# Turning a gated sum in parts, and building the split entry of a feed-forward with GpSimd

## The edit

In the mixer, the first half of the sum's columns is turned right after block 10, the second half's tokens t = 0 inside block 11 and t = 1 inside block 12; each part is rounded and subtracted by itself, and VectorE makes half of block 12's lo weights between the two sums of block 11. At the feed-forward entries of the second stack, VectorE's full copy goes; GpSimd writes hi minus shift into `xT`, and VectorE computes lo as turned x times scale minus that, straight from PSUM.

```diff
+            def less_bias(t, gain):                      # GpSimd
+                bias = gain[1]
+                toks = slice(t * P, (t + 1) * P)
+                for h in range(2):
+                    pool.wait_ge(x_rounded, 16 * (3 * DEPTH - 1 + n.less) + 8 * t + 4 * h + 4)
+                    nc.gpsimd.tensor_tensor(xT[:, BC * h:BC * (h + 1), toks], x_hi_parts[h][:, :, toks],
+                                            bias[:, BC * h:BC * (h + 1)].unsqueeze(2).broadcast_to([P, BC, P]),
+                                            ALU.subtract).then_inc(x_less, 1)
...
             def inverse_rms_of_halves(gain=None):        # GpSimd
                 for t in range(NT):
+                    if t > 0 and gain is not None:
+                        less_bias(0, gain)
                     n.sq += 1
                     pool.wait_ge(nm_sq, n.sq)
...
+                if gain is not None:
+                    less_bias(1, gain)
...
+            def turn_half_of_y(t):                       # TensorE
+                ps, done, copied, seen = ((turn_ps, tr_even, ev_even, n.even), (aux_ps, tr_odd, ev_odd, n.odd))[t]
+                pe.wait_ge(ln_ev, 2 * n.y_lin - 1 + t)
+                pe.wait_ge(copied, seen)
+                for c in range(BC):
+                    last = nc.tensor.transpose(ps[:, c * P:(c + 1) * P], tok[:, t, (BC + c) * P:(BC + c + 1) * P],
+                                               ident[:, :])
...
-                        split_linear(l, b + 1, (o_hi[i], o_lo[i]), ready(f"o{i}", 2 if i == 2 else 1), BC)
-                pe.wait_ge(y_ready, l + 1)
-                turn(KC)
+                        if b == 10:
+                            turn(BC)
+                            n.y_lin = n.lin + 1
+                        split_linear(l, b + 1, (o_hi[i], o_lo[i]), ready(f"o{i}", 2 if i == 2 else 1), BC,
+                                     (lambda: turn_half_of_y(0)) if b == 10 else None)
...
-                split_linear(l, 12, (xg_hi, x_lo), ready("y", 4), KC)
+                split_linear(l, 12, (xg_hi, x_lo), here, KC, between=lambda: turn_half_of_y(1), late=ready("y", 4))
...
                     act.wait_ge(x_turned, n.turned)      # ScalarE, round_x
-                    if bias is not None and h == 1:
-                        n.full += 1
-                        act.wait_ge(x_full, n.full)
...
+                    if b == 10:                          # ScalarE, hybrid
+                        round_y(range(2))
                     if b:
                         round_block(l, b + 2)
...
+                round_y(range(2, 4))
                 round_block(l, 13)
...
+            def rest_of_x(t, gain):                      # VectorE
...
+                    v.wait_ge(x_less, n.less)
+                    for c in range(BC):
+                        k = BC * h + c
+                        last = V.scalar_tensor_tensor(rounded(x_lo[:, k, toks]), down_ps[2 * t + h][:, c * P:(c + 1) * P],
+                                                      gain[0][:, k:k + 1], xT[:, k, toks], ALU.mult, ALU.subtract)
+                    last.then_inc(x_split, 1)
...
+                            if t == 0 and b == 10:       # VectorE, hybrid, ahead of block 11's sums
+                                rest_of_y(l, 0)
+                                rest_of_y(l, 1)
                             v.wait_ge(proj_done, 2 * n.load + 1 + t)
...
+                            if t == 0 and b == 10:
+                                rest_of_block(l, 12, [0])
+                                rest_of_y(l, 2)
...
-                for g in range(4):
-                    if g == 2:
-                        rest_of_block(l, 12)
...
+                rest_of_block(l, 12, [1])
+                rest_of_y(l, 3)
                 rest_of_block(l, 13)
```

More of the change, by code:

```diff
@@ L136, in __init__ @@
         self.hidden = 0
+        self.y_lin = 0
         self.firsts = 0
@@ L141, in __init__ @@
         self.rounded = 0
-        self.full = 0
+        self.less = 0
         self.x = 0
@@ L450, in program @@
         hid_first, first_bank, mix_half = sem("hid_first"), sem("first_bank"), sem("mix_half")
-        x_turned, x_full, x_rounded = sem("x_turned"), sem("x_full"), sem("x_rounded")
+        x_turned, x_less, x_rounded = sem("x_turned"), sem("x_less"), sem("x_rounded")
         ff_half = sem("ff_half")
@@ L502, in program @@
         low_d, low_s = sem("low_d"), sem("low_s")
-        y_ready = sem("y_ready")
         hy_hi, hy_lo, hy_read = sem("hybrid_hi"), sem("hybrid_lo"), sem("hybrid_rest_read")
@@ L533, in shift_places, with y_group, y_turned @@
             return [(0, rw_xwa), (1, rw_xg1)] if half == 0 else [(0, rw_xg2)]
+        def y_group(x, g):
+            return x[:, 2 * g:2 * g + 2, :] if g < 2 else x[:, BC:KC, (g - 2) * P:(g - 1) * P]
+        def y_turned(ps, g):
+            return ps[:, :].rearrange("p (c s) -> p c s", c=2 if g < 2 else BC)
         def gained(k):
@@ L619, in inverse_rms_rows, with inverse_rms_of_halves @@
                     inverse_rms_row(t)
-            def inverse_rms_of_halves():
+            def inverse_rms_of_halves(gain=None):
                 for t in range(NT):
+                    if t > 0 and gain is not None:
+                        less_bias(0, gain)
                     n.sq += 1
@@ L639, in inverse_rms @@
                 nc.gpsimd.tensor_tensor(rstd[:, 0:b], rstd[:, 0:b], minus_half[:, 0:b], ALU.pow).then_inc(rstd_ready, 1)
+            def less_bias(t, gain):
[6 more added lines that the diff above has]
+                                            ALU.subtract).then_inc(x_less, 1)
+                if t == NT - 1:
+                    n.less += 1
             def mod_load(k):
@@ L703, in _ @@
                         inverse_rms_row(t)
+                        less_bias(t, modulated(0, 0))
                 else:
-                    inverse_rms_of_halves()
+                    inverse_rms_of_halves(modulated(l, 0))
                 inverse_rms_of_halves()
@@ L723, in _ @@
                 power(DK_C, EPS).then_inc(*hg_rs.next("rs"))
-                inverse_rms_of_halves()
+                inverse_rms_of_halves(modulated(l, 2))
         @block.sync
@@ L1842, in first_gate_rows, with split_linear @@
                     last.then_inc(proj_done, 1)
-            def split_linear(l, b, x, w_x, kc, mid=None):
+            def turn_half_of_y(t):
[5 more added lines that the diff above has]
+                                               ident[:, :])
+                last.then_inc(done, 1)
+                if t == 0:
+                    n.even += 1
+                else:
+                    n.odd += 1
+            def split_linear(l, b, x, w_x, kc, mid=None, between=None, late=None):
                 w = Step(n.load)
@@ L1860, in products @@
                             pe.wait_ge(*w_x[of_x][c // (kc // len(w_x[of_x]))])
+                        arrivals = {(0, 0): 0, (0, 2): 1, (0, BC): 2, (1, BC): 3}
+                        first_use = (of_x, of_w) == (("lo", "hi") if of_x == "lo" else ("hi", "lo" if t else "hi"))
+                        if late is not None and first_use and (t, c) in arrivals:
+                            pe.wait_ge(*late[of_x][arrivals[t, c]])
                         last = nc.tensor.matmul(proj_ps[t][:, :], rounded(x_of[of_x][:, c, t * P:(t + 1) * P]),
@@ L1868, in split_linear @@
                 products(0, "lo", "hi", False, False)
+                if between is not None:
+                    between()
                 products(0, "hi", "lo", False, True).then_inc(proj_done, 1)
@@ L1963, in hybrid @@
                             turn(BC, W_C)
-                        split_linear(l, b + 1, (o_hi[i], o_lo[i]), ready(f"o{i}", 2 if i == 2 else 1), BC)
-                pe.wait_ge(y_ready, l + 1)
-                turn(KC)
+                        if b == 10:
[3 more added lines that the diff above has]
+                                     (lambda: turn_half_of_y(0)) if b == 10 else None)
                 n.hidden += 1
-                split_linear(l, 12, (xg_hi, x_lo), ready("y", 4), KC)
-                split_linear(l, 13, (xg_hi, x_lo), ready("y", 4), KC, lambda: turn_x(0, True))
+                here = {"hi": None, "lo": None}
+                split_linear(l, 12, (xg_hi, x_lo), here, KC, between=lambda: turn_half_of_y(1), late=ready("y", 4))
+                split_linear(l, 13, (xg_hi, x_lo), here, KC, lambda: turn_x(0, True))
             def turn_vectors():
@@ L2524, in hgrn, with round_y @@
                 nc.scalar.activation(first_gate, first_gate, ACT.Sigmoid).then_inc(first_gate_ready, 1)
+            def round_y(groups):
+                for g in groups:
+                    ps, done, seen = ((turn_ps, tr_even, n.even), (aux_ps, tr_odd, n.odd))[g % 2]
+                    act.wait_ge(done, seen + 1 + g // 2)
+                    nc.scalar.copy(rounded(y_group(xg_hi, g)), y_turned(ps, g)).then_inc(*parts_hi.next("y"))
             def hybrid(l):
@@ L2691, in take_mix, with take_x @@
```

(46 more changed lines are left out.)

## The program it belongs to

```python
def modulate(n, shift, scale):
    return n * (1.0 + scale) + shift

def second_block(...):
    for l in range(2):
        ...                                         # m: nine rows of scales, shifts and gates
        u = modulate(rms_norm_2(h, norm_w[l, 0]), m[0], m[1])
        h = h + 0.5 * m[2] * swiglu_2(u, ...)       # feed-forward entry
        u = modulate(rms_norm_2(h, norm_w[l, 1]), m[3], m[4])
        h = h + m[5] * hybrid_mixer(u, ...)
        u = modulate(rms_norm_2(h, norm_w[l, 2]), m[6], m[7])
        h = h + 0.5 * m[8] * swiglu_2(u, ...)       # feed-forward entry

def hybrid_mixer(u, ...):
    ...
    g_a, g_b, g_c = jnp.split(jax.nn.sigmoid(pg), 3, axis=-1)
    return (g_a * y_a + g_b * y_b + g_c * y_c) @ w_out    # the gated sum, and its product
```

## Baseline

| | value |
|---|---|
| time, median of 3 | 3654.26 us |
| profiled execution, its own time | 3647.83 us |
| its span | 3646.1 us |
| TensorE matmul busy | 3565.8 us (98%) |
| VectorE busy | 2194.0 us (60%) |
| ScalarE busy | 1532.0 us (42%) |
| GpSimd busy | 1052.7 us (29%) |
| mean granted TensorE clock | 0.997 |

### One profiled run, no edit

The page is one execution under the profiler, slowest core; times in us unless marked ns, Lnnn a source line. Parts: engine busy times, 40 slices in busy tenths (PEclk is TensorE's granted clock), DMA queues, the critical chain, the costliest instruction groups (busy, mean ns, idle before and its releaser), DMA issues.

```text
span 3646.1 us, 49897 instructions
## 1 busy us (share of the span) xinstructions
PE 3565.8 (98%) x19351; PEld 2880.6 (79%) x19351; DVE 2194.0 (60%) x2469; ACT 1532.0 (42%) x2049; POOL 1052.7 (29%) x567
## 2 busy tenths in 40 slices
PE   8999999999999999999999999999999999999999
PEld 6887888887888778888878787777788786787787
DVE  5666767666667367676667554456564645547654
ACT  4465444454444254444743442323443432233443
POOL 6800847503838107575038100011000000010000
PEclk9999999999999999999999999999999999999999
DMA  7745767555767247676467454321555554312463
GB/s 267 243 142 179 239 215 248 188 164 199 253 202 256 101 161 249 204 254 206 133 204 254 147 186 136 116 102 59 185 186 188 169 184 124 116 59 104 175 203 131
DMA packets 494731, 649.95 MB, mean 178 GB/s; under 512 B 17276, under 2 KB 394643, under 8 KB 494547
## 3 DMA queue, kind: packets, MB, share of 16 engines
q1 hardware_dynamic: 473508, 569.62, 47.3%
q0 software_dynamic: 19584, 75.50, 5.9%
q10 hardware_dynamic: 1454, 2.29, 0.2%
HBM read 646.29 MB, written 1.05 MB: 178 GB/s over the span
## 4 chain that ended last, share of the span: by engine, by line
issue 57%; POOLq 20%; PE 13%; POOL 7%; DMA 0%; DVE 0%; ACT 0%; SPq 0%; ACTq 0%; DVEq 0%
POOLq L658 8%; POOLq L660 6%; POOLq L662 6%; PE bank L1580 4%; PE bank L1022 3%; POOL mod_zone L665 3%; POOL modrow L665 2%; PE bank L992 2%; POOL modrow L647 1%; POOL mod_zone L647 1%; PE bank L999 1%; PE bank L1001 1%; PE bank L1000 1%; PE bank L1777 0%; POOL heads_rs L690 0%
## 5 line engine op out<-in xcount | busy, mean ns | idle before, releaser
L2666 DVE TENSOR_TENSOR wproj_lo<-wproj,wproj_hi 128x2048 fp32r<-128x2048 f32 x252 | 764.5, 3038 | 129.0 <-ACT wproj_hi L2070 129.0
L1022 PE MATMUL bank<-wproj_lo,x_hi 128*128 128x512 f32 x2112 | 537.9, 397 | 0.6 <-ACT x_hi L2061 0.6
L1022 PE MATMUL bank<-wproj_hi,x_hi 128*128 128x512 f32 x2112 | 531.4, 393 | 5.9 <-DVE arena L2800 2.4
L1022 PE MATMUL bank<-wproj_hi,x_lo 128*128 128x512 f32 x2112 | 523.7, 390 | 0.9 <-DVE x_lo L2738 0.9
L2119 ACT CAST actT_hi<-bank 128x512 fp32r<-128x512 f32 x132 | 77.5, 587 | 1046.8 <-PE bank L1050 1046.8
L1022 PEld LDWEIGHTS bank<-wproj_hi,x_hi 128*128 128x128 f32 x2112 | 396.9, 189 | 96.1 <-issue 7.5
L2070 ACT CAST wproj_hi<-wproj 128x2048 fp32r<-128x2048 f32 x252 | 470.7, 1914 | 4.5 <-DMA wproj<-in_ffn_w_gate_up 4.2
L1022 PEld LDWEIGHTS bank<-wproj_hi,x_lo 128*128 128x128 f32 x2112 | 396.7, 188 | 83.4 <-DVE x_lo L2738 1.3
L1022 PEld LDWEIGHTS bank<-wproj_lo,x_hi 128*128 128x128 f32 x2112 | 387.9, 188 | 79.5 <-ACT x_hi L2061 3.4
L2810 DVE TENSOR_TENSOR actT_lo<-bank,actT_hi 128x512 fp32r<-128x512 f32 x132 | 91.3, 691 | 570.6 <-ACT actT_hi L2119 570.6
L999 PE MATMUL bank<-wdown_hi,actT_lo 128*128 128x512 f32 x1056 | 417.0, 395 | 3.8 <-DVE actT_lo L2810 3.8
(11 more groups left out here) (442 smaller groups left out, 5340.4 us busy)
## 6 DMA issues: line engine op xcount, KB each, us to landing
wproj<-in_ffn_w_gate_up SPq DMA_DIRECT2D x336, 512.0 KB, 6.3
wdown<-in_ffn_w_down SPq DMA_DIRECT2D x132, 1024.0 KB, 4.9
wproj<-in_ffn_w_gate SPq DMA_DIRECT2D x84, 512.0 KB, 5.1
wproj<-in_ffn_w_up SPq DMA_DIRECT2D x84, 512.0 KB, 6.4
wproj<-in_w_in SPq DMA_DIRECT2D x40, 1024.0 KB, 7.3
mod_zone<-in_mod_w POOLq DMA_DIRECT2D x36, 1024.0 KB, 6.3
modrow<-in_mod_w POOLq DMA_DIRECT2D x36, 1024.0 KB, 7.5
wproj<-in_sb_w_qkv SPq DMA_DIRECT2D x96, 256.0 KB, 4.2
```

The lines of the kernel that those rows point to most:

```text
L1022: last = nc.tensor.matmul(proj_ps[t][:, :], rounded(x_part[of_x](c)[:, toks]), rounded(w_part[of_w][:, c, :]), start=start and c == 0, sto ...
L2666: V.tensor_tensor(rounded(wproj_lo[w.odd][:, cols]), src[:, cols], wproj_hi[w.odd][:, cols], ALU.subtract).then_inc(cols_lo, 1)
```

## Expected

TensorE was taken to set the end almost everywhere, and its waiting to be what could be won. Gated sums 8 us and entries 2 us, about 10 us less some for new waits, gave 3645 us, range 3637 to 3655.

## Measured

The changed kernel takes 3634.15 us, the median of six runs (3631.57 to 3637.03); six runs of the kernel before, beside it, have a median of 3651.96 (3648.37 to 3656.18). The profiled execution took 3637.03 us, with a span of 3635.2 us; it is the longest of the six, and the profiled one of the kernel before (3647.83 us) was a short one of its kind, so the two spans lie only 10.9 us apart.

What follows compares the result with a forecast made beforehand.

Steps and rivals of the forecast that it cites:

- the gated sum: Mixer, blocks 11 to 12: TensorE about 5 us ahead, VectorE's queue 4.2; gain about 4 us a layer, 8 in two.
- the entries: Four feed-forward entries of the second stack: without VectorE's full copy, 0.3 to 0.7 us gained at each, 2 in four.
- the price of the copy: Feed-forward entries: VectorE's 2.65 us copy and ScalarE's 0.40 us wait go; lo's small operations cost about the copy.
- strongest way to the other side: Four entries: GpSimd's 128x512 subtraction takes 2.9 us, lo comes 3 us late; 18 us against 8 gained, about 3664 us.

## Review

### Why the prediction was right in its direction and at the gated sum, and wrong at the entries

**The main cause.** TensorE had been waiting at two gated sums and four feed-forward entries, and the change takes a good part of that waiting away: in two profiles of each kernel no matmul ran for 80.3 and 83.2 us before, and for 70.7 and 67.4 now. With the gated sum alone turned in parts the kernel took 3641.79 us against 3651.05 beside it, 9.3 us less; with the new entries alone 3645.19, 5.9 less; with both, 3634.15 against 3651.96, 17.8 less. The two medians make 15.2; the other 2.6 lie within the intervals (ratios 0.9959 to 0.9981, 0.997 to 0.9988 and 0.994 to 0.996). From the first to the last scaled rows of the second stack, where all of the change lies, two profiles of each kernel give 1406.7 and 1407.4 us before and 1393.1 and 1391.4 now: 13.6 to 16.0 us less.

Some of the rest goes with TensorE's clock. The mean granted clock is 0.9956 over the 53 executions of the kernel before whose clocks are listed beside these runs, 0.9960 and 0.9961 with one part alone, and 0.9969 over eleven executions of the changed kernel. Among the 53, the 20 at 0.995 have a median of 3653.3 us and the 5 at 0.997 one of 3649.0; by these two medians the step from 0.9956 to 0.9969 would be about 3 us, an estimate. At the same 0.996 the kernel before has 3650.9 us (26 executions) and the changed one 3634.1 (3), 16.8 less. Whether the change itself raises the clock is not shown.

**The gated sum: right.** The forecast was that TensorE would get ahead by about 5 us a layer, that VectorE's queue of weight remainders would hold part of it back, and that about 4 us a layer, 8 in all, would be left. Between block 11 and the last products of block 12's t = 0, 11.13 us became 3.83 in the second layer. Twelve of the sixteen transposes, about 1.6 us at 1.09 for eight, are done ahead of that stretch now, so about 5.7 us of the difference was waiting (11.13 - 3.83 - 1.6). VectorE's weight remainders end 18.6 us behind block 11, where it was 24.5. Block 11 itself ends about 1.6 us later for the transposes ahead of it, so 4.3 us of that is gain, where 4.2 was forecast. At the mixer's end TensorE waits for VectorE, 1.62 us where it was 0.97. Over two profiles each of the kernel before and of the changed one, the mixers went from 405.0 and 406.9 to 400.7 and 400.5, and from 408.2 and 408.1 to 404.1 and 403.6. That is 4 to 4.6 us each, apart from the 406.9, in which the clock fell at one place more.

**The entries: the step that failed.** The prediction gave each of the four 0.3 to 0.7 us, 2 us together, from the 0.40 us for which ScalarE waited on the copy and from VectorE's lighter work. It read the entry behind a mixer and took the other two to be alike. Behind a mixer the distance between the rows of t = 0 and of t = 1 fell by only 0.2 us, from 8.28 to 8.07. Behind a feed-forward it fell by 2.86, from 9.95 to 7.09, and at the second stack's first entry by 1.6 to 2.1, from 12.1 and 12.3 to 10.2 and 10.5. There VectorE still has t = 1 of the feed-forward before it to close, and a result for it is ready: without the copy ahead of it, the closing began 0.71 us after the rows of t = 0 were taken up, where it was 4.83. VectorE's queue is in order: the full copy of t = 0, which waited for TensorE's turn (1.52 us) and took 2.64, stood ahead of that closing, and the norm, the rows, the turn and the products of t = 1 all hang on it. Behind a mixer the closing needs TensorE's last products; VectorE waits 3.03 us for them now, and the closing begins only 0.72 us earlier than before. So the step that failed is the price of the copy: the prediction took the 0.40 us for which ScalarE waited on it, and put what queued up behind it on VectorE at nothing. By the time of the kernel with the new entries alone, the term of 2 us was 5.9.

**What GpSimd has to do with it.** The prediction's strongest way to the other side, a GpSimd subtraction of 2.9 us, did not come: it takes 1.04 us, near the estimate of 1.3. (Its price was put at 18 us; 2 and 3 us at each of four entries make 20.) Two runs tell its share from that of the order. With the kernel before, and only the copy of t = 0 moved behind the closing, the entry behind a feed-forward fell from 9.95 to 8.70 us, but TensorE then waited 1.11 us for lo, the entries behind a mixer grew to 9.12, and the kernel was slower, 3655.54 against 3651.05 (ratio 1.0001 to 1.0019). With the new entries, but the shift subtracted by VectorE, the kernel took 3648.13 against 3651.47, 3.3 less; with GpSimd, 5.9 less. So, by the medians, about half of the entries' gain is the freed queue with a shorter remainder behind it, and about half is that GpSimd works beside VectorE; the intervals of the two overlap (ratios 0.998 to 0.9998 and 0.997 to 0.9988).

**The range.** The forecast was 3645 us, and the lower end of the range, 3637 us, lay 2.9 above the median that came. It started from 3654.26 us, the median of three runs, where six gave 3651.96. With the entries at 6 us instead of 2, and the gated sum at 9 instead of 8, the sum would have been 15 us and the forecast 3639, and a range as wide about it would have held the time.

### What to carry to other kernels

Price an operation on an in-order queue by what stands ready behind it, not by its duration: 2.6 us of copy that also waits for another engine held up a chain that TensorE needed. The new entry without it brought 2.9 us where the work behind it was ready, and 0.2 where that work had to wait for TensorE anyway. Read each place where a helper is called, since its neighbours in the queue differ. Moving work behind the critical operations pays only if the remainder there is short; splitting it with an idle engine is one way to make it so.

### What the runs showed of the hardware that was not expected

**GpSimd and VectorE in each other's way.** VectorE's addition of `hid` and `tok`, 128x512 with both inputs in SBUF, takes 0.69 us; beside GpSimd's subtraction of 1.04 us it took 1.27 us behind the feed-forward, where it began 0.32 us into that subtraction, and 1.50 behind the second mixer, where it began 0.08 us into one. With the subtraction on VectorE, none of the sixteen additions at this line was longer than 0.69. VectorE's gate product beside it, with one input in PSUM, kept its 0.69 while GpSimd ran. The Trainium skill, page "SBUF — State Buffer", section "SBUF: two separate sides", states that a VectorE operation with two SBUF inputs and a GpSimd operation that reads SBUF lock each other out for a whole instruction. The trace agrees with who is slowed and who is not, and nearly with by how much: the subtraction had 0.72 and 0.96 us left, and the addition was longer by 0.58 and 0.81. Behind the feed-forward the cost did not decide, since the closing began 4.12 us earlier (4.83 - 0.71); behind the mixer it took back the 0.72 us that the closing had gained.

**TensorE's clock falls at some places in every execution, and at others that change.** In all eight profiles the granted clock is below 1.00 near 1250, 2050 and 3300 us. Other falls come and go. The kernel with the new entries and the gated sum of before still has the waits of 1.60 and 1.01 us at its gated sums. Its stretches (busy time of each engine, then the granted clock, DMA share, GB/s):

```profile
2635.00:2645.00 10.00, 8.42 (x29) 6.47 (x30) 7.91 (x7) 5.61 (x5) 0.00 (x0) 0.83 0.33 103
3425.00:3435.00 10.00, 8.37 (x34) 6.12 (x33) 8.87 (x7) 7.62 (x7) 0.00 (x0) 0.83 0.96 323
```

The same place in the kernel before, with the same waits:

```profile
2630.00:2640.00 10.00, 8.14 (x35) 6.10 (x34) 9.73 (x6) 7.91 (x5) 0.00 (x0) 1.00 0.69 220
3425.00:3435.00 10.00, 7.96 (x36) 6.00 (x36) 9.59 (x7) 7.79 (x6) 0.00 (x0) 1.00 0.76 246
```

A mean of 0.83 is a mix of the two levels, 2.4 and 1.2 GHz. In the second stretch of the former kernel, behind the two waits, eight transposes took 1.95 us and eight products 2.99, where the kernel before has 1.09 for eight transposes and 2.09 for those products. In that profile the mixers took 407.10 and 409.76 us, against 405.01 and 408.17 with the clock at 1.00 there. Over the five profiles with the sum as it was before, mixer 1 took 405.0 us where the clock fell nowhere in it (twice), 406.9 and 407.1 with one fall, and 407.8 with two. In the three profiles with the sum turned in parts, the granted clock was 1.00 from 2600 to 2650 and from 3400 to 3440 us, where their sums lie; of the ten sums of the other five, three have a lower one. The Trainium skill, page "TensorE: Matmul & The Clock Gate", part 1, says that the gate's watch runs by itself and is not tied to the kernel's start, by which the same code can meet it differently in each execution. The two stretches agree with that. So the clock is one source of the spread between executions; that a wait which goes saves such falls is not shown, as no run here separates it.
